# Gate loads for four experts at a time, with two of the gather ring's places as their second buffer

## The diff under test

Three things are edited. Each load of gates in the last phase brings four tiles instead of two: 32 loads of 1 MB with contiguous runs of 1024 B, in place of 64 loads of 512 KB with runs of 512 B. The two buffers for it are a tile of SBUF and places 6 and 7 of the ring, so the gathers of the last phase use six places (`RING_B`) where they used eight. In the gate phase the products are written to PSUM with the token index innermost (a stride of four elements), and the copy writes four elements in a row where it wrote elements 64 apart.

```diff
-            RING, EXTRA, EXTRA_G = 8, 7, 5
+            RING, EXTRA, EXTRA_G, RING_B = 8, 7, 5, 6
...
-                    slot.append((n - END_G) % RING)
+                    slot.append((n - END_G) % RING_B)
...
-                                    act.activation(gate_sb[:, blk % 2, :, off * 4:off * 4 + 4].rearrange("p i t -> p t i"),
-                                                   ps_x[b % GATE_BANKS][:].rearrange("p (t i) -> p t i", i=P), ACT.Copy).then_inc(gate_out, 1)
+                                    act.activation(gate_sb[:, blk % 2, :, off * 4:off * 4 + 4],
+                                                   ps_x[b % GATE_BANKS][:].rearrange("p (i t) -> p i t", t=4), ACT.Copy).then_inc(gate_out, 1)
...
-                                            last = pe.matmul(ps_x[b % GATE_BANKS][:, x * P:(x + 1) * P], hot_row(hot1, n, 4 * y + x),
+                                            last = pe.matmul(ps_x[b % GATE_BANKS][:].rearrange("p (i t) -> p t i", t=4)[:, x, :], hot_row(hot1, n, 4 * y + x),
...
-                    a_sb, v_sb, g_raw = sb("eo_a_raw", [P, 2, DN]), sb("eo_v_raw", [P, 2, D]), sb("eo_g_raw", [P, 2, NBLK, 2, GBLK])
+                    a_sb, v_sb, g_raw = sb("eo_a_raw", [P, 2, DN]), sb("eo_v_raw", [P, 2, D]), sb("eo_g_raw", [P, NBLK, GE, GBLK])
...
+                    g_bufs = [g_raw[:], ring[:, RING_B:RING, :].rearrange("p s (a x t) -> p (s a) x t", x=GE, t=GBLK)]
...
-                            def load_gates(r):
-                                if r >= 2:
-                                    sp.wait_ge(prod, 2 * (r - 1))
-                                sp.dma_start(g_raw[:, r % 2, :, :, :], gate_d[:, :, 2 * r:2 * r + 2, :].rearrange("n p e t -> p n e t")).then_inc(g_in[r % 2], 16)
+                            def load_gates(q):
+                                if q >= 2:
+                                    sp.wait_ge(prod, GE * (q - 1))
+                                sp.dma_start(g_bufs[q % 2], gate_d[:, :, GE * q:GE * (q + 1), :].rearrange("n p e t -> p n e t")).then_inc(g_in[q % 2], 16)
...
-                                if e == GE:
-                                    load_gates(GE // 2)
-                                if e % 2 == 0 and e // 2 + 1 < ETILES // 2:
-                                    load_gates(e // 2 + 1)
+                                if e % GE == 0 and e + GE < ETILES:
+                                    load_gates(e // GE + 1)
...
-                                r = e // 2
+                                q = e // GE
...
-                                if e % 2 == 0:
-                                    dve.wait_ge(g_in[r % 2], 16 * (r // 2 + 1))
+                                if e % GE == 0:
+                                    dve.wait_ge(g_in[q % 2], 16 * (q // 2 + 1))
...
-                                dve.tensor_tensor(a, a, g_raw[:, r % 2, :, e % 2, :], ALU.mult).then_inc(prod, 1)
+                                dve.tensor_tensor(a, a, g_bufs[q % 2][:, :, e % GE, :], ALU.mult).then_inc(prod, 1)
```

## The program it belongs to

```python
def block(args):
    x_blk, idx_blk, g_blk = args            # 128 tokens, 128 chosen experts each, their gates
    u = expert_u[idx_blk]
    a = g_blk * jax.nn.gelu(jnp.einsum('tkd,td->tk', u, x_blk), approximate=False)
    return jnp.einsum('tk,tkd->td', a, expert_v[idx_blk])
```

## Where the time went without the edit

| what | us |
|---|---|
| time, median of 3 runs (3428.0 to 3432.53) | 3430.82 |
| time of the profiled execution | 3444.53 |
| its span | 3442.7 |
| TensorE busy | 3059.3 (89%) |
| VectorE busy | 2173.5 (63%) |
| ScalarE busy | 1131.7 (33%) |
| GpSimd busy | 1473.3 (43%) |
| a 512 KB load of `pin_raw`, from issue to landing, median | 4.4 |

### Its profile

The page is one execution under the profiler, slowest core; times in us unless marked ns, Lnnn a source line. Parts: engine busy times, 40 slices in busy tenths (PEclk is TensorE's granted clock), DMA queues, the critical chain, the costliest instruction groups (busy, mean ns, idle before and its releaser), DMA issues. The chain is left out here.

```text
span 3442.7 us, 42749 instructions
## 1 busy us (share of the span) xinstructions
PE 3059.3 (89%) x16184; PEld 2384.5 (69%) x16184; DVE 2173.5 (63%) x4561; ACT 1131.7 (33%) x1744; POOL 1473.3 (43%) x1107
## 2 busy tenths in 40 slices
PE   6996879697989989899999999876659999999996
PEld 5885768687778768787777777654436676676665
DVE  4244764415446768987878876687656666555456
ACT  3113551305221134333333333487612222222222
POOL 3100011301210058867867777687724444434432
PEclk9996799799999989999999999998879999999998
DMA  5333021413312199999999999999989999989992
GB/s 190 108 101 119 1 84 71 147 65 101 135 55 74 53 345 404 398 394 362 410 410 411 402 407 399 349 393 400 411 331 365 379 380 377 343 311 376 373 343 102
DMA packets 371628, 936.06 MB, mean 272 GB/s; under 512 B 32848, under 2 KB 134872, under 8 KB 370400
## 3 DMA queue, kind: packets, MB, share of 16 engines
q0 software_dynamic: 147456, 536.94, 39.9%
q1 hardware_dynamic: 223968, 396.39, 32.3%
HBM read 825.53 MB, written 107.67 MB: 271 GB/s over the span
## 5 line engine op out<-in xcount | busy, mean ns | idle before, releaser
L1734 POOL DMA_INDIRECT ex_ring<-in_expert_v,ex_idxT_sb x405 | 471.1, 1163 | 522.1 <-PE ex_ps_v L1759 231.1
L1734 POOL DMA_INDIRECT ex_ring<-in_expert_u,ex_idx_sb x307 | 391.6, 1276 | 182.0 <-issue 87.5
L114 PE MATMUL eo_ps<-eo_v_hi_sb,aT_late_hi 128*128 128x512 f32 x1024 | 410.4, 401 | 39.2 <-DVE aT_late_lo L2369 39.2
L114 PE MATMUL ex_ps_h<-aT_late_hi,ex_uT_hi_sb 128*128 128x512 f32 x1024 | 414.9, 405 | 21.4 <-issue 12.8
L1743 DVE CUSTOM_DVE_ANT_0 ex_ring<-ex_ring,ex_xg 128x1024 f32<-128x1024 f32 x307 | 368.0, 1220 | 92.5 <-DMA ex_ring<-in_expert_u,ex_idx_sb 78.9
L116 PE MATMUL ex_ps_h<-aT_late_hi,ex_uT_lo_sb 128*128 128x512 f32 x1024 | 403.7, 394 | 0.0
L115 PE MATMUL eo_ps<-eo_v_lo_sb,aT_late_hi 128*128 128x512 f32 x1024 | 402.5, 393 | 0.0
L115 PE MATMUL ex_ps_h<-aT_late_lo,ex_uT_hi_sb 128*128 128x512 f32 x1024 | 402.1, 393 | 0.0
L116 PE MATMUL eo_ps<-eo_v_hi_sb,aT_late_lo 128*128 128x512 f32 x1024 | 401.1, 392 | 0.0
L2377 DVE TENSOR_TENSOR eo_acc<-eo_acc,eo_ps 128x1024 f32<-128x1024 f32 x124 | 151.3, 1220 | 284.3 <-PE eo_ps L116 228.4
L1759 PE MATMUL ex_ps_v<-ex_ring,ex_w_sb 128*32 128x512 f32 x1620 | 233.8, 630 | 77.9 <-DMA ex_ring<-in_expert_v,ex_idxT_sb 64.8
(11 more groups left out here) (391 smaller groups left out, 6437.6 us busy)
## 6 DMA issues: line engine op xcount, KB each, us to landing
ex_u_raw<-in_expert_u SPq DMA_DIRECT2D x127, 512.0 KB
eo_v_raw<-in_expert_v SPq DMA_DIRECT2D x124, 512.0 KB
act_d<-ex_act SPq DMA_DIRECT2D x128, 256.0 KB
gate_d<-ex_gate SPq DMA_DIRECT2D x8, 4096.0 KB, 15.5
eo_g_raw<-gate_d SPq DMA_DIRECT2D x64, 512.0 KB
eo_a_raw<-act_d SPq DMA_DIRECT2D x124, 256.0 KB
pin_raw<-in_w_in SPq DMA_DIRECT2D x20, 512.0 KB, 4.4
n_row<-h_d SPq DMA_DIRECT2D x16, 512.0 KB, 6.1
```

Of the source, the lines that this page charges most:

```text
L114: pe.matmul(ps, l_hi, r_hi, start=first, stop=False)
L1734: pool.indirect_dma_start(rows(n), None, table, bass.IndirectOffsetOnAxis(at, 0)).then_inc(ring_in[slot[n]], 16)
```

## Timing with the edit

The edit cost 4.6% of the run time.

| | before | after |
|---|---|---|
| time, median of 4 runs each | 3429.41 us | 3586.8 us |
| profiled execution's span | 3442.7 us | 3590.5 us |

The ratio is 1.046, with a 95% interval of 1.0446 to 1.0474: the kernel became 157 us slower. The forecast was 98 us, with a range of about 25 to 190 us on the slower side.

A forecast was written before the change was run, and what follows sets the result against it. The prediction took TensorE to bound the last phase. Stalls of 96 and 25 us plus 2 us at its start, less 5 us for the copy and 20 us for unstalled DMA, gave about 98 us slower: 3528 us, range 3455 to 3620.

The forecast's parts named there:

- TensorE bounds the last phase: Last phase: TensorE is the bound, busy 96.54 of 100 us during shared gathers and 98.02 of 100 us later.
- cheaper gate loads return little: Last phase: cheaper gate loads return only TensorE's two to four idle us per 100, at most about 20 us.
- 24 of 32 groups would stall for 4 us each: Last phase, second half: with six places, 24 groups following after one slot each stall about 4 us, 96 us together.
- the ring would cost 25 us: Last phase, first half: four issues instead of two follow the last group, 2.5 us more; 32 x 0.8, about 25 us.
- partly hidden by lighter DMA: Last phase, first half: lighter DMA hides part of the 2.5 us of added issues, leaving 0.8 us for each group.
- the faster copy in the gate phase: Gate phase: a copy on ScalarE faster than 1094 ns saves 5 us at most, since DMA is at 1.00.
- The way named for a faster end: ScalarE paces the gate phase, copies save 59 us; gathers land in 4 us, stall 45 us: 3417 us; faster, chance 0.09.
- the first loads of 1 MB cost 2 us: Start of the last phase: 1 MB more is loaded before the first product, costing 2 us.

## Looking back

### Why the prediction was right, and where its sizes were off

The forecast was 98 us slower, for the reason that the ring of gathers has six places left of eight; measured were 157 us. The main cause stands: with the ring at six places and nothing else changed, the kernel took 136 us more (ratio 1.0388, 1.0358 to 1.0419). The last phase has two halves: in the first the ring serves both dots (rows of expert_u, multiplied on VectorE) and values groups (four gathers of expert_v each, summed on TensorE), in the second values groups alone.

*That TensorE bounds the last phase, and cheaper gate loads return little.* Right in kind, too high in size: 20 us were taken off the sum for it, and with contiguous runs of 1024 B alone, at eight places, the kernel took 5 us less (ratio 0.9983, 0.9970 to 0.9997). In the change itself the gate loads return nothing: they are also twice as large, and with them the kernel took 21 us more than with the smaller ring alone. With each load cut into two of 512 KB, two tiles apart, the ratio fell from 1.046 to 1.0414, and the first half got 16.6 us shorter. The prediction did not ask whom a 1 MB load delays: TensorE's waits for gathers in that half are 73.1 us with loads of 1 MB, 57.9 us with loads cut in two and 50.9 us with the loads of before. The Trainium skill, "DMA: Bandwidth & Descriptors", section "Bandwidth", under "Measured", has the rule to batch DMAs to 1 MiB or more, for three quarters or more of the peak bandwidth. No run here measures the bandwidth of such a load by itself; the runs show that where another engine waits for a transfer beside it, the larger load can cost time, and here the measurement decides.

*That in the second half 24 of 32 groups would stall for 4 us each, 96 us.* The mechanism is as forecast, to the count: TensorE waits 24 times, 64.3 us in all, and the half is 85.9 us longer. That 96 is near 85.9 is in part luck, because two errors cancel. The size of one wait was too large, 2.7 us for 4, because the issue of the last gather was counted beside its landing, and the trace's DMA piece has it within: with seven places the piece begins 0.26 us after the group that releases it, with no issue ahead of it. With six places one issue, not two, stands ahead of that piece: 2.0 us in the trace from the end of the group to the start of the piece (3291.52 to 3293.47) in place of the 3.2 forecast. The landing, estimated at 6.5 us, had a mean of 6.6 us over the 24 waits; 2.0 + 6.6 - 5.7 us of products between two groups gives 2.9. What brought the sum near the forecast again was a term that the prediction lacked, the clock: in this half the granted clock fell from 1.00 to 0.92, as a mean between its two levels of 2.4 and 1.2 GHz; 14 of the 24 groups that follow a wait take 2.6 to 3.7 us where a group took 1.9, and TensorE is busy 27.4 us longer with the same products. With eight idle products placed inside each of these waits, at six places, the half took 18.2 us less at a clock of 0.99, although the work had grown. The Trainium skill, "TensorE: Matmul & The Clock Gate", section "HAM oscillation — how this bites in real kernels", describes the same thing: a wait for DMA between short stretches of products lets the clock fall, and the next stretch starts cold. The trace agrees, with the 14 slow groups.

*That in the first half the ring would cost 25 us, for two more issues after the last group, partly hidden by lighter DMA.* This is the term that was most off. The half got 74.5 us longer: 54.2 us of waits and 20.2 us of busy time. Two more issues do stand ahead of the gather that a group waits for, four where there were two, but after a dot on VectorE and not after the group. With the smaller ring alone the waits grew by 32.0 us, spread over 17 waits and not 32, so that part was sized nearly right. What the term had at nothing is, first, the clock: with the smaller ring alone TensorE was busy 17.9 us longer, at a granted clock of 0.92 instead of 0.96 (in this half no run sets the clock apart from the waits). Second, the loads: with those of the whole change the half is 25 us longer again, 22.2 us of it waits, and most of that came back with the loads cut in two. The lighter DMA hid nothing where it was counted on: the mean share fell from 0.99 to 0.92 with the smaller ring alone, but during the first three landings that a group waits for it was 1.00 to 1.03, and they took 7.9 to 10.6 us, where before the first three took 7.6 to 9.0 us. With the 1 MB loads the first three took 11.7 to 13.2 us.

*That the faster copy in the gate phase is worth at most 5 us.* Right: the layout alone took 0.5 us less, which is no difference (ratio 0.9992, 0.9978 to 1.0006), with the copy at 590 ns instead of 1094. The way named for a faster end, ScalarE pacing that phase, fell with it. That DMA paces it fits its share of 1.00 there (1.01 after), but no run shows it.

*That the first loads of 1 MB cost 2 us at the start of the phase.* From the first load to the first product it is 28.7 us before (2517.9 to 2546.6) and after (2503.9 to 2532.6): nothing.

### What to carry to other kernels

A ring's depth is worth the time between the release of the last place that a consumer needs and the consumer's turn, and not its bytes. Count it in groups: with eight places and groups of four, every gather of a group could be issued while the group before it was still to come; with six, two of the four had to wait until that group was done, and the kernel took 136 us more. Buying cheaper transfers with those places loses where the engine that uses the ring is already 97% busy. Where the bound engine gets new waits, price its clock beside the waits (here 48 us of longer products beside 114 us of waits). And try smaller loads where they share the DMA engines with transfers that somebody waits for: here two loads of 512 KB, two tiles apart, in place of one of 1 MB took the ratio from 1.046 to 1.0414.

### What the runs showed of the hardware

- With the DMA share of the second half of the last phase down at 0.80, landings of gathers still scatter widely: 5.2 and 8.8 us follow each other in one chain.
- Products that wrote PSUM with a stride of four elements cost no more than those that wrote in a row: a mean of 284 ns a record against 286 ns, for float32 of 128x128.
- The copy of 128x512 from PSUM took 1094 ns where it wrote single elements 256 B apart in SBUF, and 589 ns with four elements in a row.
- With the ring at six places, 192 idle products (46.7 us of work) added inside TensorE's waits made a stretch of 394.7 us 18.2 us shorter; the granted clock in it rose from 0.93 to 0.99.
